# Value products of the block two steps back moved to mid step, ahead of the transposes

## The chip, the cores and the metric

The kernel runs on one core of a Trainium2 chip. The metric is the device time of one execution in microseconds, taken as the median of several runs. The kernel before takes 2781.6 us (three runs, 2781.2 to 2783.1).

## The reference

Two transformer layers for 1024 prompt tokens and 64 sample tokens (with 256 cached positions), model width 1024, all in float32. Layer 0 has four heads of differential attention (called A here: two score maps, combined as p0 - lam * p1, values 128 wide, an RMS norm over each head's output) and eight heads of forgetting attention (B: causal, 64 wide). Layer 1 has sixteen heads of banded attention (C: own chunk and eight before it, 64 wide). Each layer ends with a squared-ReLU MLP. Cut to what this case touches:

```
s = q k^T / 8 + bias            # per head, 128 queries against n keys
p = softmax(s)
A: w = p[0] - lam * p[1];  o = w v;  o = rmsnorm(o) * subln_g * (1 - lam_init)
B, C: o = p v
out = concat(o) @ w_out
```

## The kernel before, in words

Every engine has its own instruction stream, written out by hand, and the streams meet in counting semaphores. Dense projections run on TensorE as three products with split operands (XH*WH, XL*WH, XH*WL; lines 1574, `product`), 128 rows by 384 or 320 columns each; 24 of them make one output tile.

Attention is done in groups of one A head or two B or C heads: four groups of kind A, four of B, eight of C. A group is a row of steps. In most groups (`sec.proj`) the steps are filled up with the 216 dense products that make q, k and v of the next group; the last B group and the last C group have 192 products of the output projection instead (`"last"`). Query blocks of 128 tokens are laid into slots (`SLOTS`): seven slots for A, six for B and C, nine with one block each in the two last groups. Slots may hold two or three small blocks. There are two steps more than slots.

Step s on TensorE, before the change:

1. `scores(s)`: products of queries and keys of slot s (lines 1673 to 1685). They use half the rows of the array each, in pairs.
2. `outputs(k)` for the blocks of slot s-2: transposed softmax weights (PT) times values, into bank 6 of PSUM. In A they use the whole array (line 1729), in B and C half of its columns each, in pairs (line 1733).
3. The first 11/20 of the step's dense products, up to `turn_at`.
4. In A, `turn_output(k)` for the blocks of slot s-3 (line 1742): it turns the normalised output ON into the other columns of bank 6.
5. `turn(s-1)`: transposes of the softmax weights of slot s-1 (line 1712) into banks 2 to 5.
6. The rest of the dense products.

What the steps wait for:

```
outputs(k):      tA, tD >= k + 2 (PT of this block copied); oe >= until(s)
turn_output(k):  on2 >= k + 1; oa >= until(s); oe >= until(s + 2)     # s = slot of k
turn(s):         ttr >= 2 * until(s + 2); comb (A) or sc (B, C) of this slot
```

Here until(s) is the number of blocks in the slots before s. oe counts the outputs that VectorE has taken out of bank 6, oa those that ScalarE has, on2 the blocks that are normalised, ttr the score maps with bias that VectorE has moved to SBUF, comb and sc the softmax weights that are ready for the transposes.

Step s on VectorE: `scores` of slot s (L1313), `empty_output` of slot s-2 (L1344 and L1346 in A, L1336 in B and C; it waits until all value products of that slot are done), `empty_turned` of slot s-1 in B and C (L1324), `sums` of slot s (L1355 to L1364), in A `normed` of slot s-2 (L1386, after a power on GpSimd, L677), in the last steps the low halves of weights, queries and keys (L1394, L1279, L1283), then `empty_dense` for dense tiles that ended in this step. ScalarE does the exponentials (L869), copies half of PT (L879), the turned outputs (L887), and high halves. In the last groups it also copies dense tiles (L909), and VectorE makes the low half of the group's own output (L1439, `o7l`); TensorE waits for that at product 63, the first dense product of step 5. On the sync engine's queue the load of cached values and the store of the group's output wait for the last value products of the group.

Of the kernel before, what the change touches and what calls it, by code (L numbers as in the profile page):

```python
# [62 lines left out]
def steps_in(kind, s):  # L63

    p0, _, p1 = slot_products(kind, s)
    return [t for t, m in PRODUCTS[kind][p0:p1] if m == 3 * KT_D - 1]
# [235 lines left out]
def build_program(nc, x_in, w_in, gains_in, subg_in, bf_in, lam_in, kcache, vcache, logf_cache, alibi, rel_bias,  # L302
# [4 lines left out]
    with ctx:  # L307
# [103 lines left out]
        def wait(eng, name, value):  # L411

            if not isinstance(value, int) or value > 0:
                eng.wait_ge(sem[name], value)
# [10 lines left out]
        def ct(buf, c, k, n=1):  # L425

            o, w = CHUNKS[c]
            return buf[:, 8 * o + k * w:8 * o + (k + n) * w]
# [614 lines left out]
        def _(dve):  # L1043
# [159 lines left out]
            for sec in SECTIONS:  # L1203
# [64 lines left out]
                elif sec.kind == "ATT":  # L1268
# [34 lines left out]
                    with runs(dve, sec) as i:  # L1303
# [63 lines left out]
                        def empty_dense(t):  # L1367

                            u, c = t // 3, t % 3
                            dve.wait_ge(sem["D"], sec.at(i, "D", t + 1))  # L1370
                            if u == 0:
                                dve.wait_ge(sem["qkhi"], sec.at(i, "qkhi", 1))
                            elif u == 1:
                                dve.wait_ge(sem["qkhi"], sec.at(i, "qkhi", 2))
                                dve.wait_ge(sem["kst"], sec.at(i, "kst", 16))
                            else:
                                dve.wait_ge(sem["vst"], sec.at(i, "vst", 16))
                                dve.wait_ge(sem["T"], sec.at(i, "T", 1))
                            empty_qkv(c, u, ps[:, 7 if t == 8 else t % 2, :])
# [24 lines left out]
                        for s in range(len(sec.slots) + 2):  # L1404
                            if s < len(sec.slots):

                                wait(dve, "T", sec.at(i, "T", 1 + sec.until(s - 1) if s >= 2 else 0))
                            for k in sec.blocks(s):
                                scores(k, 0)
                                scores(k, 1)  # L1410
                            if s == 0:
                                dve.wait_ge(sem["T"], sec.at(i, "T", 1))
                                for o in range(-1, 3):
                                    if o == 0:
                                        dve.tensor_copy(V[:, 4:8, :].rearrange("p t q -> p (t q)"), ps[:, 7, :]).then_inc(sem["tD"], 1)
                                    if sec.proj or o == 0:
                                        continue

                                    o = max(o, 0)
                                    dve.wait_ge(sem["ohi"], sec.at(i, "ohi", o + 1))  # L1420
                                    dve.tensor_tensor(ct(XL, 0, o), ct(XL, 0, o).bitcast(f32), ct(XH, 0, o).bitcast(f32), ALU.subtract)\
                                        .then_inc(sem["olo"], 1)
                            for k in sec.blocks(s - 2):
                                empty_output(k)
                            ended = steps_in(sec.pace, s) if sec.proj else []
                            if len(sec.blocks(s)) == 3:
                                empty_dense(ended.pop(0))
                            if kind != "A":
                                for k in sec.blocks(s - 1):
                                    empty_turned(k)  # L1430
                            if sec.g0 == 0 and s == 0:
                                scan(0, N_PROMPT)
                            for k in sec.blocks(s):
                                sums(k)
                            if not sec.proj and s in (4, 8, 10):
                                c = (s - 3) // 3
                                t0, w = CHUNKS[c]
                                dve.wait_ge(sem["o7h"], sec.at(i, "o7h", c + 1))
                                dve.tensor_tensor(ct(XL, c, 7), OT[:, t0:t0 + w], ct(XH, c, 7).bitcast(f32), ALU.subtract)\  # L1439
                                    .then_inc(sem["o7l"], 1)  # L1440
                            if kind == "A":
                                if s == 8:

                                    low_keys(sec.at(i, "qkhi", 4))
                                for k in sec.blocks(s - 2):
                                    normed(k)
                            if sec.proj and s == len(sec.slots) - 1:
                                low_unit(0)
                                low_queries(sec.at(i, "qkhi", 3))
                            if sec.proj and s == len(sec.slots):  # L1450
                                low_unit(1)
                                if kind != "A":
                                    low_keys(sec.at(i, "qkhi", 4))
                            for t in ended:
                                empty_dense(t)
                            if sec.g0 % GROUPS == 0 and s in (1, 2):
                                low_weights(sec.loaded - 3 + s, s)
# [84 lines left out]
        def _(pe):  # L1542
# [54 lines left out]
            for sec in SECTIONS:  # L1597
# [44 lines left out]
                elif sec.kind == "ATT":  # L1642
# [3 lines left out]
                    with runs(pe, sec) as i:  # L1646
# [97 lines left out]
                        for s in range(len(sec.slots) + 2):  # L1744
                            p0, turn_at, p1 = slot_products(sec.pace, s)
                            for p in range(p0, p1 + 1):
                                if s < len(sec.slots) and p == p0:
                                    scores(s)
                                if p == p0:
                                    for k in sec.blocks(s - 2):  # L1750
                                        outputs(k)
                                if p == turn_at:
                                    if kind == "A":
                                        for k in sec.blocks(s - 3):
                                            turn_output(k)
                                    if s == 0:
                                        turn_values()
                                    elif s < len(sec.slots) + 1:
                                        turn(s - 1)
                                if p == p1:  # L1760
                                    break
                                t, m = PRODUCTS[sec.pace][p]
                                if sec.proj:
                                    c, u, bank = t % 3, t // 3, 7 if t == 8 else t % 2
                                    if m == 0:

                                        pe.wait_ge(sem["evD"], sec.at(i, "evD", {0: -2, 1: -1, 8: 0}.get(t, t - 1)))
                                        if t == 1:

                                            pe.wait_ge(sem["tA"], sec.at(i, "tA", 1))  # L1770
                                        if c == 0:
                                            weights(sec, i, u)
                                else:
                                    c, u, bank = 0, t % 4, (0, 1, 7)[t % 3]
                                    if m == 0 and t < 3:
                                        pe.wait_ge(sem["evD"], sec.at(i, "evD"))
                                        emptied(1 if t else 0)
                                    elif m == 0:
                                        pe.wait_ge(sem["evA"], sec.at(i, "evA", t - 2))
                                    if m == 0:  # L1780
                                        weights(sec, i, t)
                                    if t == 0 and m % 3 == 0:
                                        o = m // 3
                                        name = "olo" if o < 7 else "o7l"
                                        pe.wait_ge(sem[name], sec.at(i, name, o + 1 if o < 7 else 1))
                                ins = product(ps[:, bank, :], CHUNKS[c][1], c, u, 0, m, XH, KT_D, (XL, 0))
                                if m == N_MM - 1:
                                    ins.then_inc(sem["D"], 1)
# [150 lines left out]
```

## Time and profile before

| | |
|---|---|
| median of three runs | 2781.6 us |
| profiled execution: its own time | 2779.75 us |
| its span | 2778.0 us |
| granted TensorE clock | 0.997 of full speed |
| TensorE busy | 2740.3 us (99%) |
| VectorE, ScalarE, GpSimd busy | 52%, 32%, 20% |
| cached values V, output store: issue to landing | 2.0 us, 2.7 us (around the last B group) |

The span is the profiled execution from first to last instruction; the time holds a little around it. Busy time of TensorE is modelled: a matmul's record lasts longer than the distance to the next one, since they are pipelined. What a group of matmuls costs is therefore read from starts, not from durations.

### The profile page before, as it was taken

Reading aid. Unit: us, or ns where it says so; the run is one execution under the profiler, and the core shown is the slowest. Engines: PE = TensorE matmul, PEld = TensorE weight load, DVE = VectorE, ACT = ScalarE, POOL = GpSimd, SP = SyncE. Lnnn points to the kernel's source line nnn. Section 1 sums busy time; section 2 is a strip of 40 time slices with the busy share of each in tenths; the row PEclk is TensorE's granted clock in tenths of the full one; section 3 lists DMA queues with packets and bytes.
Section 4 is the critical chain, followed back from the end, with each engine's and each line's share of the span. In section 5 each row is a group of like instructions: output and inputs, shape, how many; then the busy total and the mean of one; then the engine's idle time right before and its main releaser. Section 6 shows DMA issues by size and latency. Waiting matters only on the chain.

```text
span 2778.0 us, 48559 instructions
## 1 busy us (share of the span) xinstructions
PE 2740.3 (99%) x18518; PEld 2648.9 (95%) x18518; DVE 1444.9 (52%) x3199; ACT 893.2 (32%) x1652; POOL 550.1 (20%) x347
## 2 busy tenths in 40 slices
PE   9999999999999999999989999999999999999997
PEld 9999999899999999999989999988999999999997
DVE  7766666659333333333586666665773333323335
ACT  6444433554111211111453344445522111201114
POOL 0111100452121212122400000006412121212114
PEclk9999999999999999999999999999999999999999
DMA  6311222342111111111232112133411111111113
GB/s 223 108 61 60 73 72 80 137 169 88 46 55 37 38 53 38 53 38 53 86 136 80 63 62 71 62 103 127 171 58 56 37 41 50 38 53 38 53 36 131
DMA packets 59157, 210.42 MB, mean 76 GB/s; under 512 B 7016, under 2 KB 16624, under 8 KB 55840
## 3 DMA queue, kind: packets, MB, share of 16 engines
q1 hardware_dynamic: 55648, 174.64, 18.1%
q0 software_dynamic: 3408, 34.42, 3.1%
q8 instruction: 66, 1.08, 0.2%
q14 instruction: 35, 0.29, 0.0%
HBM read 163.36 MB, written 51.97 MB: 78 GB/s over the span
## 4 chain that ended last, share of the span: by engine, by line
PE 94%; DVE 3%; issue 1%; ACT 1%; POOL 1%; DMA 0%; SPq 0%; DVEq 0%; ACTq 0%; POOLq 0%
PE ps L1574 80%; PE ps L1712 4%; PE ps L1733 4%; PE ps L1673 2%; PE ps L1729 1%; PE ps L1683 1%; PE ps L1685 1%; PE ps L1695 0%; PE ps L1562 0%; DVE XL L1118 0%; POOL RB L648 0%; DMA XRES<-x_in 0%; DVE ACC L1109 0%; POOL XL L694 0%; ACT XH L894 0%
## 5 line engine op out<-in xcount | busy, mean ns | idle before, releaser
L1574 PE MATMUL ps<-XH,WH 128*128 128x384 f32 (+1 forms) x3096 | 1024.6, 331 | 9.3 <-DVE WL L1164 2.1
L1574 PE MATMUL ps<-XH,WL 128*128 128x384 f32 (+1 forms) x3096 | 1020.3, 330 | 0.0
L1574 PE MATMUL ps<-XL,WH 128*128 128x384 f32 (+1 forms) x3096 | 1017.7, 329 | 0.0
L1574 PE MATMUL ps<-U,WH 128*128 128x384 f32 (+1 forms) x3072 | 748.4, 327 | 0.0
L611 POOL TENSOR_TENSOR WL<-WS,WH 128x1024 fp32r<-128x1024 f32 x160 | 385.2, 2410 | 1747.8 <-ACT WH L751 1747.8
L1574 PEld LDWEIGHTS ps<-XH,WH 128*128 128x128 f32 x3096 | 582.2, 188 | 20.8 <-issue 12.6
L1574 PEld LDWEIGHTS ps<-XH,WL 128*128 128x128 f32 x3096 | 582.0, 188 | 10.8 <-issue 10.8
L1574 PEld LDWEIGHTS ps<-XL,WH 128*128 128x128 f32 x3096 | 582.2, 188 | 6.6 <-issue 4.4
L1574 PEld LDWEIGHTS ps<-U,WH 128*128 128x128 f32 x3072 | 541.2, 188 | 1.1
L1574 PE MATMUL ps<-U,WL 128*128 128x384 f32 (+1 forms) x1536 | 501.6, 327 | 0.0
L751 ACT CAST WH<-WS 128x1024 fp32r<-128x1024 f32 x208 | 216.8, 1045 | 649.2 <-PE ps L1574 644.1
L1500 DVE TENSOR_TENSOR ACC<-ps,ACC 128x384 f32<-128x384 f32 (+1 forms) x336 | 178.8, 535 | 434.3 <-PE ps L1574 434.3
L1480 DVE SCALAR_TENSOR_TENSOR TU<-ps,RB 128x384 f32<-128x384 f32 (+1 forms) x192 | 102.7, 535 | 384.3 <-PE ps L1574 384.0
L869 ACT ACTIVATE PR<-PR,rows 128x640 f32<-128x640 f32 (+8 forms) x288 | 206.2, 716 | 282.8 <-DVE rows L1313 275.7
L1574 PEld LDWEIGHTS ps<-U,WL 128*128 128x128 f32 x1536 | 288.5, 188 | 0.0
L1009 ACT ACTIVATE U<-TU 128x384 fp32r<-128x384 f32 (+1 forms) x192 | 97.6, 509 | 592.2 <-DVE TU L1480 591.8
L1313 DVE CUSTOM_DVE_ANT_0 PR<-ps,BIAS 128x640 f32<-128x640 f32 (+8 forms) x288 | 196.2, 681 | 61.3 <-issue 58.1
L1324 DVE COPY PT<-ps 128x640 f32<-128x640 f32 (+6 forms) x120 | 72.8, 622 | 155.1 <-PE ps L1712 155.1
L879 ACT COPY PT<-ps 128x640 f32<-128x640 f32 (+8 forms) x160 | 83.5, 543 | 170.6 <-PE ps L1712 169.8
L1712 PE MATMUL ps<-ident,PR 128*128 128x128 f32 (+1 forms) x996 | 126.3, 273 | 1.8 <-DVE rows L1313 1.2
L1483 DVE TENSOR_TENSOR TS<-TU 128x384 f32<-128x384 f32 (+1 forms) x192 | 121.6, 633 | 6.6
L1712 PEld LDWEIGHTS ps<-ident,PR 128*128 128x128 f32 (+1 forms) x996 | 113.5, 140 | 6.5 <-DVE rows L1313 2.7
(147 smaller groups left out, 2098.8 us busy)
## 6 DMA issues: line engine op xcount, KB each, us to landing
WS<-w_in SPq DMA_DIRECT2D x209, 512.0 KB, 4.4
k_out<-KT SPq DMA_DIRECT2D x16, 672.0 KB, 3.5
x_scr<-XRES POOLq DMA_DIRECT2D x6, 1536.0 KB, 5.7
v_out<-VT SPq DMA_DIRECT2D x16, 544.0 KB, 4.9
o_scr<-OT SPq DMA_DIRECT2D x14, 544.0 KB, 2.7
XRES<-x_scr POOLq DMA_DIRECT2D x4, 1536.0 KB, 8.0
BIAS<-nc_scr SPq DMA_DIRECT2D x8, 672.0 KB, 4.8
toep_scr<-rel_scr SPq DMA_DIRECT2D x1, 5120.0 KB, 22.5
```

The costliest lines, as they stand in the source:

```text
L611: pool.tensor_tensor(WL[u][:, :], WS[STAGE[u]][:, :], WH[u][:, :].bitcast(f32), ALU.subtract)\
L751: act.copy(WH[u][:, :], WS[st][:, :]).then_inc(sem["whi"], 1)
L869: act.activation(weights, weights, ACT.Exp, bias=NM[:, q:q + 1], scale=-1.0, accum_out=L[:, q:q + 1])\
L879: ins = act.copy(dst, src)
L1009: act.activation(ct(U, c, u), TU[:, t % 2, 0:w], ACT.Square).then_inc(sem["uhi"], 1)
L1313: dve.tensor_tensor_reduce(out=PR[:, s % 2, m, o:o + n].rearrange("p (b w) -> p b w", b=nb), in0=ps[:, bank:bank + nb, at:at + n // nb], i ...
L1480: dve.scalar_tensor_tensor(out=TU[:, t % 2, 0:w], in0=ps[:, t % 6, 0:w], scalar=0.0, in1=RB[:, o:o + w], op0=ALU.max, op1=ALU.mult).then_i ...
L1483: dve.tensor_tensor(TS[:, t % 2, 0:w], TU[:, t % 2, 0:w], TU[:, t % 2, 0:w], ALU.mult).then_inc(sem["um"], 1)
L1500: dve.tensor_tensor(acc, bank, acc, ALU.add).then_inc(sem["evD"], 1)
L1574: return pe.matmul(bank[:, 0:w], wt, xt, start=m == 0, stop=m == 3 * tiles - 1, skip_group_check=False)
L1712: ins = pe.transpose(both(m)[0:v, (a + n) * P:(a + n + 1) * P], PR[:, s % 2, m, a * P + o:a * P + o + v], ident[:, :])
L1733: ins = pe.matmul(ps[f, 6, c:c + P], V[0:v, t, f], PT[0:v, m, a + o // P, :], **ends)
```

## The change

On TensorE, `outputs(k)` for slot s-2 is called at `turn_at`, directly ahead of `turn_output` and `turn`, in all groups and steps. On VectorE, the evictions of the outputs come behind the eviction of a dense tile in the steps with three blocks (there is one in each B and C group with projection). Nothing else changes: no instruction is added or removed.

```diff
@@ -1420,11 +1420,11 @@
                                     dve.wait_ge(sem["ohi"], sec.at(i, "ohi", o + 1))
                                     dve.tensor_tensor(ct(XL, 0, o), ct(XL, 0, o).bitcast(f32), ct(XH, 0, o).bitcast(f32), ALU.subtract)\
                                         .then_inc(sem["olo"], 1)
-                            for k in sec.blocks(s - 2):
-                                empty_output(k)
                             ended = steps_in(sec.pace, s) if sec.proj else []
                             if len(sec.blocks(s)) == 3:
                                 empty_dense(ended.pop(0))
+                            for k in sec.blocks(s - 2):
+                                empty_output(k)
                             if kind != "A":
                                 for k in sec.blocks(s - 1):
                                     empty_turned(k)
@@ -1746,10 +1746,9 @@
                             for p in range(p0, p1 + 1):
                                 if s < len(sec.slots) and p == p0:
                                     scores(s)
-                                if p == p0:
+                                if p == turn_at:
                                     for k in sec.blocks(s - 2):
                                         outputs(k)
-                                if p == turn_at:
                                     if kind == "A":
                                         for k in sec.blocks(s - 3):
                                             turn_output(k)
```

## Rows read from the trace of the kernel before

**Rows 1.** The page: the chain that ended last, and weight loads in part 5.
```profile
PE 94%; DVE 3%; issue 1%; ACT 1%; POOL 1%; DMA 0%; SPq 0%; DVEq 0%; ACTq 0%; POOLq 0%
L1574 PEld LDWEIGHTS ps<-XH,WH 128*128 128x128 f32 x3096 | 582.2, 188 | 20.8 <-issue 12.6
```

**Rows 2.** Timeline of TensorE, step 3, third A group (start, duration, engine, line).
```profile
209.20 0.34 PE L1574 MATMUL ps<-XL,WH 128*128 128x384 f32 x1
209.38 0.27 PE L1742 MATMUL ps<-ident,ON 128*128 128x128 f32 x1
```

**Rows 3.** Timeline, step 6: a value run, the second product and two evictions behind it.
```profile
227.51 1.83 PE L1729 MATMUL ps<-V,PT 128*128 128x128 f32 x14
...
229.36 0.34 PE L1574 MATMUL ps<-XL,WH 128*128 128x384 f32 x1
229.38 0.35 DVE L1344 TENSOR_SCALAR ON<-ps,rows 128x128 f32<-128x128 f32 x1 [0.97 <-PE ps L1729]
...
229.99 0.35 DVE L1344 TENSOR_SCALAR ON<-ps,rows 128x128 f32<-128x128 f32 x1
```

**Rows 4.** Timeline, last B group: TensorE released by VectorE.
```profile
507.89 0.08 DVE L1313 DVE_READ_ACCUMULATOR2_ANT rows<- 128x1 f32 x1
...
508.02 0.88 PE L1712 MATMUL ps<-ident,PR 128*128 128x128 f32 x6 [0.24 <-DVE rows L1313]
```

**Rows 5.** Timeline, step 8, the end of the third A group.
```profile
238.27 0.38 PE L1729 MATMUL ps<-V,PT 128*128 128x128 f32 x2
...
239.30 1.55 DVE L1283 TENSOR_TENSOR Kl<-KT,Kh 128x1344 fp32r<-128x1344 f32 x1
239.46 1.80 POOL L677 TENSOR_TENSOR stats<-stats,small 128x1 f32<-128x1 f32 x1 [2.70 <-DVE stats L1346]
240.25 0.38 PE L1742 MATMUL ps<-ident,ON 128*128 128x128 f32 x2
...
241.29 0.29 DVE L1386 TENSOR_SCALAR ON<-ON,stats 128x128 f32<-128x128 f32 x1 [0.44 <-POOL stats L677]
241.94 0.27 PE L1742 MATMUL ps<-ident,ON 128*128 128x128 f32 x1
```

**Rows 6.** Busy times in a window, 66 to 303 us: the four A groups.
```profile
66.00:303.00 237.00, 236.99 (x1678) 220.77 (x1676) 163.89 (x524) 111.79 (x241) 32.45 (x40) 1.00 0.23 79
```

**Rows 7.** Timeline of TensorE, a C group: scores to values, values to products.
```profile
1459.58 0.31 PE L1685 MATMUL ps<-Kh,Ql 64*128 64x320 f32 x2
1459.82 1.31 PE L1733 MATMUL ps<-PT,V 128*64 128x128 f32 x20
...
1461.31 0.31 PE L1574 MATMUL ps<-XH,WH 128*128 128x320 f32 x1
```

**Rows 8.** Timeline of TensorE, C groups: products to values, scores to products.
```profile
1493.78 0.34 PE L1574 MATMUL ps<-XL,WH 128*128 128x384 f32 x1
1494.05 0.55 PE L1733 MATMUL ps<-PT,V 128*64 128x128 f32 x6
...
1513.79 0.31 PE L1685 MATMUL ps<-Kh,Ql 64*128 64x320 f32 x2
...
1514.31 0.33 PE L1574 MATMUL ps<-XH,WH 128*128 128x384 f32 x1
```

**Rows 9.** Timeline, last C group, step 5.
```profile
1895.39 1.37 DVE L1439 TENSOR_TENSOR XL<-OT,XH 128x384 fp32r<-128x384 f32 x1
...
1895.71 1.31 PE L1733 MATMUL ps<-PT,V 128*64 128x128 f32 x20
...
1899.39 0.44 PE L1574 MATMUL ps<-XH,WH 128*128 128x384 f32 x1 [0.60 <-ACT OC L909]
```

**Rows 10.** Timeline, last B group step 5, last C group steps 8 and 9.
```profile
527.23 1.53 PE L1733 MATMUL ps<-PT,V 128*64 128x128 f32 x24
...
1922.21 0.55 PE L1712 MATMUL ps<-ident,PR 128*128 128x128 f32 x3 [0.71 <-DVE rows L1313]
...
1926.06 0.77 PE L1733 MATMUL ps<-PT,V 128*64 128x128 f32 x10 [0.77 <-ACT PT L879]
```

## Prediction, made before the changed kernel ran

> **What bounds the kernel now.** I read the share of busy time first, then the chain of waits, then the timeline of one step of each kind of group. The chain is 94% TensorE [rows 1], and the waits of TensorE inside attention sum to a few us. So whatever makes TensorE's queue longer is paid in full, and what shortens another engine's work is worth nothing. The timeline must then answer two questions: does the moved work make TensorE wait, and does its new neighbour make it dearer? In the four A groups TensorE never waits: 236.99 of 237.0 us are covered, and VectorE is busy for 163.9 of them, 69% [rows 6]. The turned output starts 0.18 us after the product before it, the distance of two products of that width [rows 2].
>
> **A groups: a wait that was paid half a step earlier.** `turn_output` waits for oe >= until(s + 2) with s the block's slot, which is the step's number less 3. That counts every output up to slot step-2, the very ones that `outputs` computes in this step. Until now their products ran at the head of the step and VectorE had half a step to take them out of bank 6. Now they stand directly ahead of the instruction that waits for their eviction, and the transposes and half the step's dense products queue behind it. The cost is a round trip:
> - VectorE starts on the output 0.04 us after the run of value products ends (227.51 + 1.83 = 229.34, start 229.38) and needs 0.35 us [rows 3]. TensorE starts 0.05 us after VectorE's last record ends (507.97, start 508.02) [rows 4]. So the turned output starts 0.44 us behind the end of the run.
> - Without a wait it would start before the modelled end: 14 products last 1.83 us at 0.28 each, so they are 0.12 apart [rows 3], and a full-array successor starts 0.16 or 0.17 before the end. The stall is 0.44 + 0.17 = 0.61 us.
> - The weight load behind a stall is not hidden; I add 0.05. A step with one block costs 0.65 us.
> - With two blocks the second eviction starts 0.61 us after the first (229.99 against 229.38) [rows 3], because the sum of squares comes between. That step costs 1.26 us.
>
> The wait stands in steps 3 to 8. The slots two steps back hold 1, 1, 1, 2, 2, 1 blocks: 4 x 0.65 + 2 x 1.26 = 5.1 us a group.
>
> The end of the group has one more. The last output, turned behind the last dense product, needs block 0 normalised. Its value products now end late: eviction, sum of squares, then VectorE's low keys and GpSimd's power. Counted from the end of the run (238.65), the power ends at 2.61 us (239.46 + 1.80), the scaling starts 0.03 later, takes 0.29 [rows 5], and TensorE follows 0.05 after: 2.98 us. TensorE would get there at 0.49 (first turned output after its stall) + 1.69 (240.25 to 241.94 [rows 5]) = 2.18. That is 0.8 us more. One group: 5.1 + 0.8 = 5.9 us; four groups: 23.7 us.
>
> Is VectorE there when the run ends? It must have finished the step's scores, which the transposes at the same place wait for anyway, and what it put off from the step before: softmax sums, norm, dense eviction, all behind the eviction that now comes at mid step. A group is a quarter of the window, 59 us, and VectorE's work 41 of them [rows 6], so on average 2 us of each of the nine steps are free. The fullest stretch from one mid step to the next is from step 6 to 7 (two evictions, sums, two norms, low weights, low queries, a dense tile); by my count along the timeline it still fits, with less than 1 us to spare. Bounds for the 24 waits: 0.44 us each (10.6), if the early start of a successor is only how ends are modelled, and 0.5 us each more than my value (+12), if VectorE is late.
>
> **B and C groups: no new wait, one more change of array shape.** Their `outputs` need oe of earlier slots and PT copies half a step older; the transposes wait for scores and softmax as before, and VectorE takes the output out while they run (0.3 us against ten or more transposes). The eviction that it now does ahead, of the dense tile in the three-block step, ended before mid step and keeps its bank in time. What changes is the neighbourhood. Scores use half the rows, values half the columns, dense products and transposes the whole array. Changing from one to another shows:
> - Leaving a whole-array run costs nothing: the second product starts 0.02 us after the end of the run [rows 3].
> - Leaving a run of half-array products costs 0.2: behind values the second product starts at 1461.31, the run ends at 1461.13 [rows 7]; behind scores it is 1514.31 and 1514.10 [rows 8].
> - Entering values costs the same from scores (-0.07 from the end of the run [rows 7]) as from products (-0.07 [rows 8]).
>
> Before: scores, values, products, transposes: one exit, from values into products. After: scores, products, values, transposes: the exit from scores into products (0.2), and one from values into transposes, which no row shows. Below it is 0, if transposes can follow a column-split run like a full one; above it is the 0.21 of a product. I take 0.15, since the shape must change but a transpose starts from a shorter load. 40 steps with scores, values and transposes (four in each of ten groups) cost 6.0 us. In the step behind the last slot nothing stands between, and 10 such steps gain 0.05 each. Together 5.5 us (bounds -2 and +9).
>
> A rule speaks against this term. Weight loads average 188 ns [rows 1] while dense products start 0.17 us apart, all on the same rows, so loads do run beside products. The Trainium skill, TensorE: Matmul & The Clock Gate, section "The mechanism", says that a load overlaps products in flight only when the row group differs. By that rule every whole-height load would be exposed in either order and this term would be 0. The trace disagrees in the dense runs, so I keep the term.
>
> **The two last groups.** Ordinary steps as above: 10 x 0.15 = 1.5 us. Step 5 is special: its first dense product needs `o7l`, VectorE's low half of the group's own output. It ends at 1896.76, and the value products cover TensorE until 1897.02 [rows 9]. Now the dense products come first, find it missing and start at about the old time. The tenth waits for ScalarE's copy until 1899.39 in any case [rows 9], so starting earlier could gain nothing, and the values' own time comes on top behind it: 1.31 + 0.07 in C, 1.53 + 0.07 in B [rows 10]: 3.0 us. In C, step 9, the wait of the values for ScalarE's copy (0.77 idle [rows 10]) is gone, since they come half a step later; the next transposes do not wait there: -0.8. In C, step 8, transposes wait 0.71 us for VectorE [rows 10] and hide the change of shape. Sum 3.7 us (bounds 1 and 6).
>
> **Queues.** SyncE's load of cached values and the store of the group's output leave some 2 us later. The cached values are needed several steps on, and the next group's instructions behind the store wait for dense tiles that end later still. In the last groups the load of head 6 moves with the store; its first use is in step 1, a full step behind its landing. I cost these at nothing; if the cover were gone, 2 us a group end.
>
> **Sum.** 23.7 + 5.5 + 3.7 = 32.9 us. The profiled execution took 2779.75 us (span 2778.0, the rest around it unchanged): 2812.7. The median of the runs is 1.85 above it: 2814.5 us.
>
> **Rivals.**
> 1. Changes of shape are free in this order. For it: full runs leave freely. Against it: scores into products, 0.2. Without the B and C term and its part in the last groups: 2814.5 - 5.5 - 1.5 = 2807.5. Chance 0.08.
> 2. VectorE is late in A. For it: less than 1 us of margin at 69% busy. Against it: the margin is there in every step that I counted. 24 waits longer by 0.5 us: 2826.5. Chance 0.10.
> 3. Faster: values and transposes form one run of plain float32, and each run saves the return into the dense stream, 0.2 us at most, 88 times (20 A steps, 54 and 14 others): -17.6. It decides once the A waits cost less than 17.6 / 24 = 0.73 us each on average; with the bare eviction exposed (24 x 0.35 = 8.4), and the last groups' 0: 2772.4. Against it: leaving the whole-array run costs 0.02 us [rows 3], so there is nothing to save. Chance 0.04.
> 4. The wait does not bite, because the count refers to older outputs: then A costs nothing and 2790.8 is left (5.5 + 3.7). Against it: my reading of the count. Chance 0.05.
>
> **How the numbers follow.** The forecast holds 0.73, for 2804 to 2824. A measurement of this kernel tells 0.2% (5.6 us) from no change. Slower by more than that: the forecast, rivals 1 and 2, most of rival 4: 0.93. Within: 0.03. Faster: 0.04. The range, 2800 to 2827, takes in the bounds of the A waits (down 5, up 12) and rivals 1 and 2.
>
> **What would show it.** Right: on TensorE, L1742 gets idle time ended by L1344, about 24 times, 0.4 to 1.1 us each, in two sizes, and 0.8 at the end of each A group ended by L1386; B and C groups with projection grow by 0.5 to 0.7 us each with no wait; L1574 waits about 1 us for L1439 in both last groups; L1733 no longer waits for L879. Wrong: A groups that keep their time, waits for L1344 much longer than 1.1 us (VectorE late), or B and C groups that keep or shorten their time.

## Result and profile after: slower by 1.2%, as forecast

The changed kernel takes 2814.20 us in the median (2813.61 to 2815.08), the kernel before 2781.4 us beside it: a ratio of 1.0119, with a 95% interval of 1.0105 to 1.0133. That is the median of three executions; a fourth, at a granted clock of 0.751, took 3865.60 us and is compared with nothing. The forecast was 2814.5 us. The profiled execution took 2813.61 us (span 2811.8, granted clock 0.996); that of before took 2779.75, so the two traces differ by 33.9 us.

The page of the changed kernel, parts 1 and 4. TensorE's busy share fell from 99% to 98%. In the chain that ended last PE gave up 7 points, and "issue" has 7 more [rows 1]; the page alone does not say where:
```profile
PE 2753.2 (98%) x18518; PEld 2647.3 (94%) x18518; DVE 1446.2 (51%) x3199; ACT 893.4 (32%) x1652; POOL 549.8 (20%) x347
PE 87%; issue 8%; DVE 3%; ACT 1%; POOL 1%; DMA 0%; DVEq 0%; SPq 0%; POOLq 0%; ACTq 0%
```

What TensorE waits for, changed kernel (us in total, times, longest). L1742 is the turned output, L1574 a dense product. The first three lines are new, and the prediction named them; the last one it had as a wait that stays, and it is longer (0.9 us in all before):
```profile
PE ps L1742 <- DVE ON L1344: 16.8, 24, 1.1
PE ps L1742 <- DVE ON L1386: 2.2, 4, 0.6
...
PE ps L1574 <- DVE XL L1439: 2.0, 2, 1.0
...
PE ps L1574 <- ACT OC L909: 1.4, 2, 0.7
```

Such a total counts only from the modelled end of the run ahead. What a wait costs is the distance between starts, less the distance that the same pair has in a full stream (0.11 us between value products). So I also took group lengths, from one group's turned values to the next one's:

| stretch | before | after | difference |
|---|---|---|---|
| A groups | 60.86, 60.83, 60.79, 60.93 | 67.13, 67.34, 67.28, 67.43 | +6.27, +6.51, +6.49, +6.50 = 25.8 |
| B groups with projection | 65.93, 65.95, 64.25 | 66.47, 66.47, 64.79 | +0.54, +0.53, +0.54 = 1.6 |
| C groups with projection | 61.28, 5 of 60.73, 59.59 | 61.49, 5 of 61.23, 60.08 | +0.21, 5 of +0.50, +0.49 = 3.2 |
| last B group and the layers behind it | 945.13 | 947.49 | +2.4 |
| last C group to the last matmul's start | 892.50 | 893.49 | +1.0 |

The sum is 34.0. The first C group differs by 0.06 and 0.26 us even in two runs in which nothing of B and C is changed at that place (experiments 1 and 10), so its +0.21 says little. The last two stretches hold long dense parts that differ by up to a microsecond or two between executions, so within their attention groups I compare the starts of the transposes of each step, counted from the group's turned values (after less before, us, nine steps with transposes):

```
last B group:  0.01 0.12 0.17 0.25 1.81 1.98 2.13 2.26 2.12
last C group:  0.01 0.10 0.27 0.41 1.76 1.89 2.02 1.92 0.97
```
Four things stand in these two lines: about 0.13 for each ordinary step, 1.56 and 1.35 at step 5, -0.95 at step 9 of C, and no more growth where the transposes wait for VectorE anyway.

Timeline, third A group of the changed kernel: step 3 (one block), step 7 (two), step 8 and the end of the group, rows picked from it [rows 2, 3, 5]:
```profile
220.95 1.28 PE L1729 MATMUL ps<-V,PT 128*128 128x128 f32 x10
222.27 0.35 DVE L1344 TENSOR_SCALAR ON<-ps,rows 128x128 f32<-128x128 f32 x1 [2.19 <-PE ps L1729]
222.68 0.33 PE L1742 MATMUL ps<-ident,ON 128*128 128x128 f32 x1 [0.44 <-DVE ON L1344]
...
251.84 0.80 PE L1729 MATMUL ps<-V,PT 128*128 128x128 f32 x4
252.68 0.35 DVE L1344 TENSOR_SCALAR ON<-ps,rows 128x128 f32<-128x128 f32 x1 [1.47 <-PE ps L1729]
253.28 0.34 DVE L1344 TENSOR_SCALAR ON<-ps,rows 128x128 f32<-128x128 f32 x1
253.77 0.43 PE L1742 MATMUL ps<-ident,ON 128*128 128x128 f32 x2 [1.13 <-DVE ON L1344]
...
257.87 0.35 DVE L1344 TENSOR_SCALAR ON<-ps,rows 128x128 f32<-128x128 f32 x1 [1.37 <-PE ps L1729]
258.37 0.43 PE L1742 MATMUL ps<-ident,ON 128*128 128x128 f32 x2 [0.54 <-DVE ON L1344]
258.48 1.55 DVE L1283 TENSOR_TENSOR Kl<-KT,Kh 128x1344 fp32r<-128x1344 f32 x1
258.64 1.80 POOL L677 TENSOR_TENSOR stats<-stats,small 128x1 f32<-128x1 f32 x1 [4.05 <-DVE stats L1346]
260.47 0.29 DVE L1386 TENSOR_SCALAR ON<-ON,stats 128x128 f32<-128x128 f32 x1 [0.44 <-POOL stats L677]
260.81 0.33 PE L1742 MATMUL ps<-ident,ON 128*128 128x128 f32 x1 [0.55 <-DVE ON L1386]
261.38 0.50 PE L1673 MATMUL ps<-Kh,Qh 64*128 64x512 f32 x2 [0.24 <-issue]
```
VectorE is idle ahead of each first eviction (2.19, 1.47, 1.37 us) and starts 0.04 us behind the run: it is not late. That holds for all 24 (1.2 to 2.6 us idle, start 0.04 us behind the run). With two blocks the second eviction starts 0.60 us after the first, and TensorE waits for it too. The last row is one that the prediction did not have: behind the last turned output the next group's scores start 0.57 us later, not 0.26.

Timeline of TensorE, a C group of the changed kernel: scores, then products, and values, then transposes [rows 7, 8]:
```profile
1488.95 0.31 PE L1685 MATMUL ps<-Kh,Ql 64*128 64x320 f32 x2
1489.19 0.42 PE L1574 MATMUL ps<-XH,WL 128*128 128x320 f32 x1
1489.44 0.31 PE L1574 MATMUL ps<-XH,WH 128*128 128x320 f32 x1
...
1491.29 1.31 PE L1733 MATMUL ps<-PT,V 128*64 128x128 f32 x20
1492.53 1.31 PE L1712 MATMUL ps<-ident,PR 128*128 128x128 f32 x10
```
There is no wait here, but two exits from half-array work where there was one.

Timeline, last C group, step 5, rows picked: the first dense product now meets the missing low half, and the tenth still waits for ScalarE [rows 9]:
```profile
1928.69 1.36 DVE L1439 TENSOR_TENSOR XL<-OT,XH 128x384 fp32r<-128x384 f32 x1
1928.71 0.40 PE L1685 MATMUL ps<-Kh,Ql 64*128 64x512 f32 x2
1930.11 0.44 PE L1574 MATMUL ps<-XH,WH 128*128 128x384 f32 x1 [1.00 <-DVE XL L1439]
...
1932.67 0.45 PE L1574 MATMUL ps<-XH,WH 128*128 128x384 f32 x1 [0.71 <-ACT OC L909]
1933.40 0.87 PE L1733 MATMUL ps<-PT,V 128*64 128x128 f32 x11
```

### The profile page after: what moved, and what is told of

It is laid out like the page before. It is cut to its first block, busy times and chain, and to the rows that moved or that the text cites. A ratio compares the mean times of both kernels' runs of the same rounds, so it can differ in the third digit from the quotient of the medians.

```text
span 2811.8 us, 48559 instructions
## 1 busy us (share of the span) xinstructions
PE 2753.2 (98%) x18518; PEld 2647.3 (94%) x18518; DVE 1446.2 (51%) x3199; ACT 893.4 (32%) x1652; POOL 549.8 (20%) x347
## 4 chain that ended last, share of the span: by engine, by line
PE 87%; issue 8%; DVE 3%; ACT 1%; POOL 1%; DMA 0%; DVEq 0%; SPq 0%; POOLq 0%; ACTq 0%
PE ps L1574 75%; PE ps L1712 4%; PE ps L1733 4%; PE ps L1673 1%; PE ps L1683 1%; PE ps L1685 1%; POOL stats L677 1%; PE ps L1562 0%; PE ps L1695 0%; DVE XL L1118 0%; PE ps L1729 0%; POOL RB L648 0%; DVE PR L1359 0%; DVE ACC L1109 0%; ACT XH L894 0%
## 5 line engine op out<-in xcount | busy, mean ns | idle before, releaser
L1574 PE MATMUL ps<-XH,WH 128*128 128x384 f32 (+1 forms) x3096 | 1023.8, 331 | 11.8 <-DVE WL L1164 2.1
L1574 PE MATMUL ps<-XH,WL 128*128 128x384 f32 (+1 forms) x3096 | 1019.0, 329 | 0.0
L1574 PE MATMUL ps<-XL,WH 128*128 128x384 f32 (+1 forms) x3096 | 1016.9, 328 | 0.0
L1574 PE MATMUL ps<-U,WH 128*128 128x384 f32 (+1 forms) x3072 | 748.2, 327 | 0.0
L1574 PEld LDWEIGHTS ps<-XH,WH 128*128 128x128 f32 x3096 | 582.1, 188 | 24.2 <-issue 12.7
L1574 PEld LDWEIGHTS ps<-XH,WL 128*128 128x128 f32 x3096 | 582.1, 188 | 10.9 <-issue 10.3
L1574 PEld LDWEIGHTS ps<-XL,WH 128*128 128x128 f32 x3096 | 582.1, 188 | 7.9 <-issue 5.5
L1574 PEld LDWEIGHTS ps<-U,WH 128*128 128x128 f32 x3072 | 541.1, 188 | 1.1
L1574 PE MATMUL ps<-U,WL 128*128 128x384 f32 (+1 forms) x1536 | 501.5, 326 | 0.0
L1574 PEld LDWEIGHTS ps<-U,WL 128*128 128x128 f32 x1536 | 288.5, 188 | 0.0
L1486 DVE TENSOR_TENSOR U<-TS,U 128x384 fp32r<-128x384 f32 (+1 forms) x192 | 111.3, 580 | 11.9
```

The costliest lines, as they stand in the source:

```text
L1486: dve.tensor_tensor(ct(U, c, 4 + u), TS[:, t % 2, 0:w], ct(U, c, u).bitcast(f32), ALU.subtract)\
L1574: return pe.matmul(bank[:, 0:w], wt, xt, start=m == 0, stop=m == 3 * tiles - 1, skip_group_check=False)
```

## Experiments

My theory: the loss is three separate things, the waits in A, the changes of array shape in B and C, and step 5 of the last groups. The main rivals: values that stand late cost TensorE something wherever they are, waits or none; VectorE is short of time in A; array shapes are free and B and C grow for another reason.

**1 and 2. The change in A alone, and in B and C alone.** The place of `outputs` is chosen by kind:
```
-  if p == turn_at:          # values for all kinds
+  if p == (turn_at if kind == "A" else p0):     # first run
+  if p == (p0 if kind == "A" else turn_at):     # second run
```


> The changed kernel with the move in the A groups alone; B and C groups as before. Theory: the cost in A is the wait of the turned output for VectorE's eviction, 6.3 to 6.5 us a group as the changed kernel's trace has it, 25.7 us in all: 2807. B and C groups (60.7 and 65.9 us between their value transposes) keep the length that they had before. Rival (the groups' costs depend on each other, or the changed order of VectorE's dense eviction carries part of it): A groups fall below 6 us more, or B and C groups stay longer than before.

> The changed kernel with the move in the B and C groups alone. Theory: 0.5 us a group in the ten groups with projection without any wait, 2.35 and 1.0 us in the two last groups: 8.1 us in all, 2789.5. A groups 60.8 us as before, and no wait of TensorE for L1344 or L1386. Rival (nothing in B and C, all of the difference comes from A): 2781.5.

A alone: 2806.86 us (2805.91 to 2807.59) against 2780.96, ratio 1.0095 (1.0078 to 1.0112). Its A groups grow by 6.26, 6.57, 6.50, 6.52 and no other group by more than 0.06. B and C alone: 2788.47 us, ratio 1.0029 (1.0019 to 1.0039); A groups within 0.02, B +0.54 to 0.55, C +0.50 in five (+0.90 in the first, which varies), no wait on L1742. 25.9 and 7.5 add to 33.4, against 32.8 for the whole, whose own executions lie 1.5 us apart: the parts are independent, and the A groups are three quarters of it. The stretch with the last B group grew by 4.0 us here and by 2.4 with the whole change, though the group itself grew alike (2.05 and 2.12): that is how far its dense part varies.

**3. Values one dense product behind the scores,** in all groups: the neighbours change, and in the A groups and the groups with projection no wait comes. In the two last groups the first product meets the wait for L1439 (2.0 us in two), as expected.
```
-  if p == turn_at:
+  if p == p0 + 1:
```


> The values stand one dense product behind the scores in all groups, and far ahead of the transposes, which is the place of before but for one product. Theory of array shapes: each step with scores in B and C gets one more exit from half-array work into whole-array work, 0.20 us: 0.8 us a group with projection (0.5 in the changed kernel), about 1.4 to 2.5 us in each last group, where the first product also waits for L1439; A groups 0 within 0.1. Together 11 to 13 us: 2793. Rival (the neighbourhood of the transposes or the later place in the step costs, not the shapes): B and C groups as before, 2782.

2792.06 us, ratio 1.0042 (1.0028 to 1.0056). C groups grow by 0.76 (six of seven), so 0.19 for each of four steps; B by 0.82 to 0.90; the A groups, where values use the whole array, by -0.02 to +0.19. The A groups' growth lies at one place: in the three looped ones the next scores start 0.37 to 0.45 us behind the last turned output, not 0.21 to 0.28. Here the order is scores, products, values, products, and both exits are of the dear kind. Timeline of TensorE in that run, C group:
```profile
1472.71 0.31 PE L1685 MATMUL ps<-Kh,Ql 64*128 64x320 f32 x2
1472.95 0.44 PE L1574 MATMUL ps<-XH,WL 128*128 128x384 f32 x1
1473.32 1.31 PE L1733 MATMUL ps<-PT,V 128*64 128x128 f32 x20
1474.56 0.44 PE L1574 MATMUL ps<-XH,WH 128*128 128x384 f32 x1
1474.84 0.34 PE L1574 MATMUL ps<-XL,WH 128*128 128x384 f32 x1
```
One dense product between two half-array runs adds a way out and a way in. Shapes are not free, and the place of the values by itself costs A nothing but that turn of the loop: the change in A is its waits. The kernel before has the comparison too, by starts. Behind values the next two products start 0.20 and 0.28 us later in C, whose values use half the columns, and 0.03 and 0.26 in A, whose values use the whole array: leaving half-array work costs 0.19. From a product to values it is 0.27 in C and 0.18 in A: entering it costs 0.09. The Trainium skill, TensorEngine Tiling (Array Packing), section "Key Properties", says that changing the tiling mode drains TensorE. The trace agrees in both directions, with these two prices. The run in [rows 3], which cost nothing to leave, is a run of A's and changes no mode.

**4. The turned output six dense products later than the transposes,** in A:
```
   if p == turn_at: values, transposes
+  if p == turn_at + 6 and kind == "A":
+      for k in sec.blocks(s - 3): turn_output(k)
```


> The changed kernel, but in A the turned output (L1742) comes six dense products behind the transposes. Theory of the round trip: the transposes (0.1 to 0.9 us) and six products (1.0 us) cover the eviction of 0.7 us (one block) and nearly all of the 1.3 us (two blocks), so the waits for L1344 in steps 3 to 8 fall from 16.8 us to under 2; the end of each group keeps its wait for L1386 and is as late as in the changed kernel or later. A groups 61.5 to 62.5 us instead of 67.3, the kernel 2793 to 2796. Rival (A's cost is the late work of VectorE as a whole, not this one wait): the wait moves to the transposes or to scores, and A groups stay above 65 us.

2800.42 us, ratio 1.0073 (1.0056 to 1.009); A groups +2.78 to +2.88. It recovers 13.8 us of 32.8: every wait for L1344 is gone, so the eviction behind the values was what TensorE paid for. I had expected 18 us or more, since I had not followed the queues behind the moved step. TensorE's waits in that run:
```profile
PE ps L1742 <- DVE ON L1386: 5.2, 4, 1.3
PE ps L1673 <- ACT PT L879: 2.9, 9, 0.4
PE ps L1673 <- issue: 1.7, 6, 0.5
```
The last scaling is as late as before while TensorE arrives earlier, and ScalarE, which takes out the turned output ahead of the turned scores, now frees the scores' banks too late. By starts the 2.8 us that are left of a looped group are 1.45 at the last turned output (1.60 behind the product ahead of it, not 0.15), 0.3 at the turn of the loop and about 1.1 in three waits of scores for ScalarE's copy.

**5. Low keys ahead of the last eviction,** the changed kernel otherwise:
```
+  if kind == "A" and s == 8: low_keys(sec.at(i, "qkhi", 4))
   for k in sec.blocks(s - 2): empty_output(k)
```


> The changed kernel with VectorE's low half of the keys (L1283) in front of the last eviction of an A group instead of behind it. Theory of the group's end: L1283 holds up both GpSimd's power and the scaling L1386 and so the last turned output; without it the wait for L1386 (2.2 us, 4 times) goes, and in the looped groups the 0.3 us behind it, while the last wait for L1344 grows by up to 0.5 us since VectorE has only about 1 us free there for 1.55 us of work. A groups shorter by 0.4 to 1.1 us than in the changed kernel (67.1 to 67.4), the kernel 2811 to 2813. Rival (the power is slow by itself, or the chain is bound elsewhere): the wait for L1386 stays.

2811.35 us (2809.88 to 2812.83), ratio 1.011; A groups 66.38, 66.30, 66.20, 66.41, that is 0.75 to 1.1 less than with the change alone. The wait for L1386 is gone. Timeline, rows picked, at the end of the third A group of this run (TensorE's line numbers are one lower here):
```profile
254.61 1.55 DVE L1283 TENSOR_TENSOR Kl<-KT,Kh 128x1344 fp32r<-128x1344 f32 x1
256.57 0.43 PE L1741 MATMUL ps<-ident,ON 128*128 128x128 f32 x2 [0.55 <-DVE ON L1344]
256.83 0.55 POOL L677 TENSOR_TENSOR stats<-stats,small 128x1 f32<-128x1 f32 x1 [4.07 <-DVE stats L1346]
257.42 0.29 DVE L1386 TENSOR_SCALAR ON<-ON,stats 128x128 f32<-128x128 f32 x1 [0.66 <-POOL stats L677]
258.29 0.27 PE L1741 MATMUL ps<-ident,ON 128*128 128x128 f32 x1
258.49 0.50 PE L1672 MATMUL ps<-Kh,Qh 64*128 64x512 f32 x2
```
GpSimd's power takes 0.55 us, not 1.80: the difference is VectorE's long two-operand instruction beside it. With nothing to wait for at the end, the next scores follow 0.20 us behind the last turned output, although this run still loops.

**6. The A groups written out,** with no loop over the last three:
```
-  attention(0, "A", 1, 3, True)
+  attention(0, "A", 1, 1, True)
+  attention(0, "A", 2, 1, True)
+  attention(0, "A", 3, 1, True)
```


> The changed kernel with the loop over the second to fourth A group written out three times. Open point: in three of the four A groups of the changed kernel the scores of the next group start 0.56 to 0.59 us behind the last turned output, where it was 0.2 to 0.28 before. Theory A: it is the turn of the loop (branch, counter, the waits' computed values), which TensorE's queue used to run ahead of and which a wait in the loop's last instruction now exposes; written out, the distance falls to 0.2 to 0.3 and the groups by 0.3 us each, 1 us in all. Theory B: scores wait for something real (keys, score buffers): 0.56 stays.

2814.19 us (2814.01 to 2814.38), ratio 1.012, so the whole did not change measurably. In the trace the A groups grow by 6.30, 6.16, 6.18, 6.28 us. The distance from the last turned output to the next scores is 0.26, 0.26, 0.26 and 0.30 us, against 0.30, 0.59, 0.57 and 0.56 with the loop. Timeline of TensorE, end of the second A group, without the loop (line numbers two higher) and then with it:
```profile
193.69 0.33 PE L1744 MATMUL ps<-ident,ON 128*128 128x128 f32 x1 [0.51 <-DVE ON L1388]
193.94 0.50 PE L1675 MATMUL ps<-Kh,Qh 64*128 64x512 f32 x2
```
```profile
193.51 0.33 PE L1742 MATMUL ps<-ident,ON 128*128 128x128 f32 x1 [0.55 <-DVE ON L1386]
194.10 0.50 PE L1673 MATMUL ps<-Kh,Qh 64*128 64x512 f32 x2 [0.26 <-issue]
```
The turn of the loop costs 0.3 us where the last instruction of the pass had to wait, and nothing in experiment 5, where it had not. I read it so: with a stream that never stops, the sequencer goes through the branch while matmuls are still queued. These two measurements fit that; the queue itself is not shown. Experiment 3 doesn't fit it as it stands: there nothing waits at the end of the pass either, and the turn still costs 0.15 us. That stays open.

**7. Step 5 of the two last groups as before:**
```
+  if p == (p0 if not sec.proj and s == 5 else turn_at):
```


> The changed kernel with the values of step 5 in the two last groups back at the head of the step. Theory: they cover the wait for VectorE's low half of the output (L1439, 2.0 us, twice) there; back at the head the wait goes, and ScalarE's copy (L909) is waited for as before. The last B group with what follows and the last C group with its tail each lose 1.4 to 1.5 us against the changed kernel: 2811.7. Rival (ScalarE's copy or the DVE chain is the bound of that step): the wait moves, and no more than 0.5 us is lost.

2810.78 us, ratio 1.0108, with no wait for L1439. At step 5 the transposes' delay against before grows by 0.01 in B and 0.03 in C, where the whole change had 1.56 and 1.35: 2.9 us for the two. At the last transposes B stands at +0.38 and C at -0.37.

**8. Softmax sums ahead of the eviction,** VectorE's order in A turned round:
```
+  if kind == "A":
+      for k in sec.blocks(s): sums(k)
   for k in sec.blocks(s - 2): empty_output(k)
```


> The changed kernel, but in A VectorE does the softmax sums and the combination before the eviction of the outputs, in the time in which it would wait for the value products. Theory: in the changed kernel VectorE is ready whenever a run of values ends, so the wait is the bare round trip and relieving VectorE gains nothing: waits for L1344 stay at 16.8 us, 24 times, the kernel at 2814 within 1.5. Rival (VectorE late in some groups): waits fall by 2 us or more, the kernel to 2812 or less. If the sums come to lie so that they delay the eviction, the waits grow.

2819.98 us, ratio 1.0141; A groups 7.59 to 7.64 longer than before, 4.7 us more in four than with the change. Waits for L1344 rise from 16.8 to 20.7 us over the same 24. Those with one block grow unevenly: from the last value product to the turned output it is 0.77, 1.33 and 1.17 us in the first three steps of a looped group, not 0.72; with two blocks it stays at 1.41. The rest of the 4.7 us is one new wait of 0.9 us, of the first group's transposes in step 1 for VectorE. The second of the looped steps in its timeline (TensorE's line numbers three higher):
```profile
234.28 1.17 PE L1732 MATMUL ps<-V,PT 128*128 128x128 f32 x9
...
235.57 0.62 DVE L1364 SCALAR_TENSOR_TENSOR PR<-PR,stats 128x384 f32<-128x384 f32 x1
236.11 0.35 DVE L1344 TENSOR_SCALAR ON<-ps,rows 128x128 f32<-128x128 f32 x1
...
236.51 0.33 PE L1745 MATMUL ps<-ident,ON 128*128 128x128 f32 x1 [1.05 <-DVE ON L1344]
```
That is what rival 2 looks like: the run ends at 235.45 and the eviction starts 0.66 us later, behind VectorE's own work. It needed a changed order to come about.

**9. All three orders together:** experiments 4 and 5, and ScalarE empties the turned scores first.
```
   for k in sec.blocks(s - 1): empty_turned(k)
+  if kind == "A":
+      for k in sec.blocks(s - 3): empty_output(k)   # was ahead
```


> The run with the turned output six dense products behind the transposes, and two orders more, in the A groups alone: VectorE makes the next block's low keys ahead of the last eviction, and ScalarE empties the turned scores ahead of the turned output. In that run an A group was 2.8 us longer than before and TensorE waited 5.2 us for VectorE's scaling at the group ends, 2.9 us for ScalarE in front of the scores and 1.7 us for its own loop. If all that is left of the A groups' loss is these queues' orders, the first two waits go and an A group is 0.1 to 0.5 us longer than before (60.9 to 61.3 us): the kernel comes to 2789 to 2791 us, B and C as in the changed kernel. If the rival holds, that values ahead of the whole-array transposes cost TensorE itself in A, the waits go and some 1 us a group stays: 2793 us or more. If the orders only move the waits, L1742 waits for L1344 again and the time stays near 2800.

2796.18 us (2794.14 to 2799.76), ratio 1.0052 (1.0037 to 1.0068); A groups +1.50 to +1.70. The two waits that I aimed at are gone or small, but a third came:
```profile
PE ps L1741 <- DVE ON L1344: 3.5, 4, 0.9
PE ps L1741 <- DVE ON L1386: 0.7, 4, 0.2
```
The reason, in that run's timeline: VectorE begins the low keys 0.21 us before the last values end (244.85 against 245.06), and the eviction stands behind them until 246.31.
```profile
244.68 0.38 PE L1728 MATMUL ps<-V,PT 128*128 128x128 f32 x2
244.85 1.54 DVE L1283 TENSOR_TENSOR Kl<-KT,Kh 128x1344 fp32r<-128x1344 f32 x1
246.31 0.34 DVE L1344 TENSOR_SCALAR ON<-ps,rows 128x128 f32<-128x128 f32 x1
246.80 0.43 PE L1741 MATMUL ps<-ident,ON 128*128 128x128 f32 x2 [0.86 <-DVE ON L1344]
```
A faster TensorE turned a good order (experiment 5) into a bad one. My expectation missed by 1.0 to 1.6 us a group, and the kernel's 2789 to 2791 us by 5 or more. By starts, the two turned outputs of step 8 come 1.17 us behind the product ahead of them, not 0.15, and the last one 0.49, not 0.15; with 0.3 for the turn of the loop that is 1.7 us, all that a looped group grew by (1.69, 1.69, 1.70). Nothing is left for values ahead of whole-array transposes in themselves: in five of six steps the first transpose starts 0.11 us behind the last value product, the distance in a stream. The rival of experiment 9, a whole microsecond of that kind, is out.

**10. The kernel before with late values only where they took a wait away,** steps 9 and on of the two last groups:
```
-  if p == p0:
+  if p == (turn_at if not sec.proj and s >= 9 else p0):
```


> The kernel before with the one place of the change that took a wait away: in the two groups without projection, values at mid step from step 9 on only. My theory: the values of step 9 of the C group no longer wait for ScalarE's copy of the turned scores (0.77 us in the kernel before), nothing else moves: 0.8 us shorter, 2780.3 us against 2781.1, at the edge of what five rounds tell apart. Rival: the wait moves to the next transposes or the exit from values into transposes (0.1 to 0.2 us a step) eats it: 2781 us.

2780.07 us (11 executions) against 2781.16, ratio 0.9997 with an interval of 0.9988 to 1.0006: no difference that the times can tell. In the trace the wait of L1733 for ScalarE is gone, and the last transposes of the C group come 0.96 us earlier against the step before (a difference to before of +0.85 at step 8, -0.11 at step 9); in B they stay where they were (0.00 and -0.01), since they wait for VectorE. The +0.85 is not the edit's: it stands there from the group's first step on, ahead of anything that is changed, and the run of B and C alone has the same +0.95 at the same place. So one part of the change does help, by about 1 us in 2780, and no run shows it in the time.

## Why the prediction was right

- **"The cost is a round trip" (A, steps 3 to 8).** 24 waits, in two sizes, of L1742 for L1344: shown by the rows, by experiment 4 (gone when the step moves away) and by 8 (longer when the eviction is put off). Predicted stall with one block 0.61 us, measured 0.72 - 0.11 = 0.61 in three of four, 0.70 in step 8. In the first group, which is not looped, it is 0.70 in all four. With two blocks 1.405 - 0.11 = 1.30 instead of 1.21. The forecast's 0.05 us from VectorE's end to TensorE is right for 9 of the 24; in the others it is 0.147.
- **"The weight load behind a stall", 0.05.** In a looped group the transposes behind a single turned output start 0.193 us after it, not 0.108: 0.085; in the five steps together it is 0.4.
- **"The end of the group has one more", 0.8.** 0.86 - 0.15 = 0.71, with GpSimd's power beside the low keys as its cause, which experiment 5 shows. The turn of the loop, 0.3 in three groups, was missing from the sum.
- Together 3 x 0.61 + 0.70 + 2 x 1.30 + 0.4 + 0.71 + 0.3 = 6.5 us for a looped group against the 5.9 forecast: 25.8 instead of 23.7 for four. The term came out 8% too small. The surplus of 0.6 us is the turn of the loop (0.3), the two double waits (0.2), step 8 (0.1) and the reloads (0.1), less 0.1 at the end.
- **"Is VectorE there when the run ends?"** Yes: it is idle for at least 1.2 us ahead of each of the 24. Rival 2 did not come.
- **"One more change of array shape", 0.15.** In the trace the values' last start to the first transpose is 0.20 us and from there to the second 0.17, 0.15 in all above the stream of transposes. With 0.05 back at a group's end that gives 0.55 a group, measured 0.50 to 0.54. Experiment 3 shows the mechanism with 0.19 a step for one product in between. Rival 1 falls. Two readings under this term were off without harm: [rows 3] shows no change of shape (A's values use the whole array), and entering values looked free because I counted from the modelled end of the run before; by starts it costs 0.09. Before and after the change there is one entry into values in each step, so the sum stands. The rule of the Trainium skill that was weighed there (TensorE: Matmul & The Clock Gate, "The mechanism") would have left these groups as they were; they grew by 0.5 us.
- **Step 5 of the last groups, 3.0.** 1.56 + 1.35 = 2.9, and experiment 7 takes that back. The starting wait stands on L1439, and L909's follows, as forecast. **Step 9 of C, -0.8:** -0.95. The two groups are 2.12 and 0.97 us longer at their last transposes, 3.1 together, where 3.7 was forecast: the transposes of B's step 9 hide a change of shape too, and C's step 9 gave more.
- **Rival 3** (one joined run of float32 saves the return into the dense stream) is out: in experiment 9 values and transposes adjoin in A with no wait between them, and the waits and the loop alone make up the whole growth; nothing was saved. Its 88 runs are 90 by my count now (24 in A, 50 and 16 in the others). **Rival 4** (the wait doesn't bite) is out by the 24 waits.

The total, 32.9 forecast and 33.9 between the profiled executions (32.8 between the medians), is closer than its parts: A came 2.1 us above, B and C with projection 0.7 below (4.8 instead of 5.5), the last groups 0.6 below. That these cancel, so that 2814.5 meets 2814.20, is luck; the mechanisms are not.

## What to carry to other kernels

When a producer is moved directly ahead of an instruction that waits for its result's eviction, write down the round trip (end of run, eviction, wake, for every buffer in the chain) and look at what is queued behind the waiter; engine shares say nothing of it. Moving the waiter away instead is worth trying, but each queue that it passes has an order made for the old place: VectorE's and ScalarE's had to be turned here too, and VectorE's new order then cost 1 us a group by itself. Runs that use part of TensorE's array are best left adjacent to each other: one whole-array product put between them cost 0.19 us a step here.

## What the runs showed that I had not expected

- The turn of a loop costs 0.3 us when the last matmul of the pass has waited (0.57 against 0.26 us unrolled), and nothing in experiment 5, looped without the wait (0.20). In experiment 3 it cost 0.15 with no wait ahead (0.37 to 0.45 against 0.21 to 0.28 before); why is open.
- TensorE starts at one of two distances behind VectorE's eviction: 0.056 us (222.620 to 222.676) or 0.147 us (258.224 to 258.371). One place in a kernel keeps its value; in the looped A groups the single waits of steps 3 to 5 have the short one (0.72 from the last value product), in the first group, which is written out, and in step 8 the long one (0.81); with all four written out it is 0.81 in every single wait. The transposes behind take half of that back: they start 0.91 us behind the last value product with the short distance, and 0.95 with the long one. So it goes with how the code is laid out; what decides it stays open.
- GpSimd's one-column power takes 0.55 us alone and 1.80 us where VectorE's 1344-column subtraction has begun 0.16 us ahead of it; it ends 0.41 us behind that one (260.44 against 260.03). The Trainium skill, SBUF — State Buffer, section "Who interferes with whom", says that a VectorE instruction with two inputs in SBUF contends with a GpSimd instruction that reads SBUF, and that such contention is an exclusive lock. The trace agrees: the power ends only after the subtraction has.
- The total in the list of waits (16.8 us for 24) is less than the price by starts (0.61, 0.70 and 1.30 us: 20.8 us), because a wait is counted from the modelled end of the run.
